# Stacking the real and imaginary halves of the inverse transform on the partitions in a Hyena layer

### What does this kernel compute?

```python
def hyena_mixer(u, conv_w, conv_b, h_fwd, h_bwd, bias):
    uc = depthwise_conv(u, conv_w, conv_b, 1, 1).astype(F32)
    L = uc.shape[1]                       # 4096
    x0, x1, v = jnp.split(uc, 3, axis=-1)
    z = v * x1
    filt_circ = jnp.concatenate([h_fwd, jnp.zeros((1, D_C), F32), h_bwd[1:][::-1]], axis=0)
    zf = jnp.fft.rfft(z, n=2 * L, axis=1)
    hf = jnp.fft.rfft(filt_circ, n=2 * L, axis=0)
    y = jnp.fft.irfft(zf * hf[None], n=2 * L, axis=1)[:, :L] + z * bias.astype(F32)
    return (y * x0).astype(u.dtype)
```

### What was edited?

The product spectrum is written twice in stage 2: `Y1` holds (real, imaginary) and `Y2` holds (-imaginary, real), each as 128 columns per channel. GpSimd still writes `Y1`; VectorE writes `Y2` with two further operations per step. In stage 3 a channel takes two matmuls with 128 columns each, `Y1` by the cosine half and `Y2` by the sine half of `g1b`, and their result has the real part on partitions 0 to 63 and the imaginary part on partitions 64 to 127. A PSUM bank then holds four channels and not two, so there are 16 evictions of 128x512 per group and not 32 of 64x512. In stage 4 the 64 + 64 rows are contracted by one matmul with `irs`, which holds `ir` above `ii`.

```diff
--- before.py
+++ after.py
@@ -1221,8 +1221,7 @@
         mc = sb("mc", [128, 64, 128], BF16)
         ms = sb("ms", [128, 64, 128], BF16)
         msn = sb("msn", [128, 64, 128], BF16)
-        ir = sb("ir", [64, 128, 32], BF16)
-        ii = sb("ii", [64, 128, 32], BF16)
+        irs = sb("irs", [128, 128, 32], BF16)
         cst = sb("cst", [128, 768], F32)
         e1b = sb("e1b", [64, 128], BF16)
         g1b = sb("g1b", [128, 256], BF16)
@@ -1231,7 +1230,8 @@
         BIG = sb("BIG", [128, 16384], BF16)
         ZZ = sb("ZZ", [64, 2, 8192], BF16)
         Hs = sb("Hs", [128, 3, 2, 2, 64], F32)
-        Y = sb("Y", [128, 2, 64, 64], BF16)
+        Y1 = sb("Y1", [128, 64, 2, 64], BF16)
+        Y2 = sb("Y2", [128, 64, 2, 64], BF16)
         zg = sb("zg", [128, L], BF16)
         x0g = sb("x0g", [128, L], BF16)
         yc = sb("yc", [128, 2, L], BF16)
@@ -1246,8 +1246,8 @@
         P.dma("sp", mc[:].rearrange("p a b -> p (a b)"), T["mcb"], writes=[r_m])
         P.dma("sp", ms[:].rearrange("p a b -> p (a b)"), T["msb"], writes=[r_m])
         P.dma("sp", msn[:].rearrange("p a b -> p (a b)"), T["msnb"], writes=[r_m])
-        P.dma("sp", ir[:].rearrange("p a b -> p (a b)"), T["irb"], writes=[r_m])
-        P.dma("sp", ii[:].rearrange("p a b -> p (a b)"), T["iib"], writes=[r_m])
+        P.dma("sp", irs[0:64, :, :].rearrange("p a b -> p (a b)"), T["irb"], writes=[r_m])
+        P.dma("sp", irs[64:128, :, :].rearrange("p a b -> p (a b)"), T["iib"], writes=[r_m])
         P.dma("sp", cst[0:64, 0:128], T["e1"], writes=[r_c])
         P.dma("sp", cst[:, 128:384], T["g1"], writes=[r_c])
         P.dma("sp", cst[:, 384:640], T["g2"], writes=[r_c])
@@ -1259,7 +1259,8 @@
         Zh = ZZ[0:64, 0, :].rearrange("p (c b) -> p c b", b=128)
         Zz = ZZ[0:32, 1, :].rearrange("p (c b) -> p c b", b=128)
         A = BIG[:, :].rearrange("p (r k s c) -> p r k s c", r=2, k=64, s=2)
-        Bv = BIG[0:64, :].rearrange("p (r n c) -> p r n c", r=2, n=128)
+        Bst = BIG[:, 0:8192].rearrange("p (n c) -> p n c", n=128)
+        r_Y2 = Res("Y2")
         r_zh, r_zz, r_big, r_Y, r_zg, r_x0g = Res("zh"), Res("zz"), Res("big"), Res("Y"), Res("zg"), Res("x0g")
         r_lo = r_hi = r_big
         r_yc = [Res("yc0"), Res("yc1")]
@@ -1307,23 +1308,29 @@
                      writes=[tr_])
                 P.tt("dve", tb, xz, Hs[:, hj, :, 1:2, :].broadcast_to([128, 2, 2, 64]), ALU.mult, reads=[r, hr],
                      writes=[tr_])
-                P.tt("pool", Y[:, 0, :, ks].rearrange("p c k -> p k c"), ta[:, :, 0, :], tb[:, :, 1, :], ALU.subtract,
+                P.tt("pool", Y1[:, :, 0, ks].rearrange("p c k -> p k c"), ta[:, :, 0, :], tb[:, :, 1, :], ALU.subtract,
                      reads=[tr_], writes=[r_Y])
-                P.tt("pool", Y[:, 1, :, ks].rearrange("p c k -> p k c"), tb[:, :, 0, :], ta[:, :, 1, :], ALU.add,
+                P.tt("pool", Y1[:, :, 1, ks].rearrange("p c k -> p k c"), tb[:, :, 0, :], ta[:, :, 1, :], ALU.add,
                      reads=[tr_], writes=[r_Y])
+                P.tt("dve", Y2[:, :, 1, ks].rearrange("p c k -> p k c"), ta[:, :, 0, :], tb[:, :, 1, :], ALU.subtract,
+                     reads=[tr_], writes=[r_Y2])
+                P.stt(Y2[:, :, 0, ks].rearrange("p c k -> p k c"), tb[:, :, 0, :], -1.0, ta[:, :, 1, :], ALU.mult,
+                      ALU.subtract, reads=[tr_], writes=[r_Y2])
             P.dma("sp", zg[hp:hp + 64, :], T["zx"][0, c0:c0 + 64, :], writes=[r_zg])
             P.dma("sp", x0g[hp:hp + 64, :], T["zx"][1, c0:c0 + 64, :], writes=[r_x0g])
-            for c2 in range(32):
+            for c4 in range(16):
                 j, r = pb_r.next()
-                for cc in range(2):
-                    c = c2 * 2 + cc
-                    o = pb[0:64, j, cc * 256:(cc + 1) * 256]
-                    P.mm(o, Y[:, 0, c, :], g1b[:], start=True, stop=False, reads=[r_Y, r_c], writes=[r])
-                    P.mm(o, Y[:, 1, c, :], g2b[:], start=False, stop=True, reads=[r_Y, r_c], writes=[r])
+                for cc in range(4):
+                    c = c4 * 4 + cc
+                    o = pb[:, j, cc * 128:(cc + 1) * 128]
+                    P.mm(o, Y1[:, c, :, :].rearrange("p r k -> p (r k)"), g1b[:, 0:128], start=True, stop=False,
+                         reads=[r_Y, r_c], writes=[r])
+                    P.mm(o, Y2[:, c, :, :].rearrange("p r k -> p (r k)"), g1b[:, 128:256], start=False, stop=True,
+                         reads=[r_Y2, r_c], writes=[r])
                 eng = "act" if ecnt[0] % 4 else "dve"
                 ecnt[0] += 1
-                P.cp(eng, Bv[:, :, :, c2 * 2:c2 * 2 + 2], pb[0:64, j, :].rearrange("p (c r n) -> p r n c", c=2, r=2),
-                     reads=[r], writes=[r_lo, r_hi])
+                P.cp(eng, Bst[:, :, c4 * 4:c4 * 4 + 4], pb[:, j, :].rearrange("p (c n) -> p n c", c=4),
+                     reads=[r], writes=[r_big])
             zv = zg[hp:hp + 64, :].rearrange("p (a b) -> p b a", b=128)
             xv = x0g[hp:hp + 64, :].rearrange("p (a b) -> p b a", b=128)
             yv = yc[hp:hp + 64, ctile, :].rearrange("p (a b) -> p b a", b=128)
@@ -1333,8 +1340,7 @@
                 for nn in range(16):
                     nb = nq * 16 + nn
                     o = pb[hp:hp + 64, j, nn * 32:(nn + 1) * 32]
-                    P.mm(o, Bv[:, 0, nb, :], ir[:, nb, :], start=True, stop=False, reads=[r_lo, r_hi, r_m], writes=[r])
-                    P.mm(o, Bv[:, 1, nb, :], ii[:, nb, :], start=False, stop=True, reads=[r_lo, r_hi, r_m], writes=[r])
+                    P.mm(o, Bst[:, nb, :], irs[:, nb, :], start=True, stop=True, reads=[r_big, r_m], writes=[r])
                 gj, gr = gt_r.next()
                 gv = gt[hp:hp + 64, gj, :].rearrange("p (b a) -> p b a", a=32)
                 P.stt(gv, zv[:, nq * 16:(nq + 1) * 16, :], bias, pb[hp:hp + 64, j, :].rearrange("p (b a) -> p b a", a=32),
```

### Where does the old version spend its time?

The page is one execution under the profiler, slowest core; times in us unless marked ns, Lnnn a source line. Parts: engine busy times, 40 slices in busy tenths (PEclk is TensorE's granted clock), DMA queues, the critical chain, the costliest instruction groups (busy, mean ns, idle before and its releaser), DMA issues. The chain is left out here.

```text
span 6690.4 us, 71090 instructions; the slowest of 8 cores (6668.0 to 6690.4 us)
## 1 busy us (share of the span) xinstructions
PE 4000.2 (60%) x21736; PEld 1952.5 (29%) x21736; DVE 2292.8 (34%) x3342; ACT 2218.1 (33%) x3391; POOL 1036.4 (15%) x1350
## 2 busy tenths in 40 slices
PE   0783114454564468999968621254545536699999
PEld 0340001112454223444424200021134423244444
DVE  4213455441445322121212145554324452222222
ACT  2435414333333442121224543243323325322221
POOL 0120031001423100010102201300023411000010
PEclk9995555565565679999979855555555558899999
DMA  2541020123000773111134310202321029510101
GB/s 78 179 157 56 25 90 13 65 82 113 17 17 10 221 260 103 57 38 54 41 130 173 115 52 22 81 1 92 108 61 32 7 70 302 189 60 32 63 32 51
DMA packets 212388, 560.13 MB, mean 84 GB/s; under 512 B 69614, under 2 KB 108654, under 8 KB 200558
## 3 DMA queue, kind: packets, MB, share of 16 engines
q1 hardware_dynamic: 158832, 368.90, 17.7%
q0 software_dynamic: 53184, 186.68, 7.2%
HBM read 355.23 MB, written 200.28 MB: 83 GB/s over the span
## 5 line engine op out<-in xcount | busy, mean ns | idle before, releaser
L174 PE MATMUL pup<-hc,wuP 128*128 128x512 bf16 x4096 | 900.1, 382 | 66.2 <-ACT rr L187 27.9
L174 PE MATMUL pdn<-wd,aT 128*128 128x512 bf16 x4096 | 896.0, 382 | 52.2 <-POOL aT L197 52.2
L187 ACT ACTIVATE rr<-pup 128x512 f32<-128x512 f32 x512 | 301.1, 595 | 898.4 <-PE pup L174 826.3
L174 PEld LDWEIGHTS pup<-hc,wuP 128*128 128x128 bf16 x4096 | 401.4, 98 | 562.1 <-issue 90.2
L174 PEld LDWEIGHTS pdn<-wd,aT 128*128 128x128 bf16 x4096 | 402.0, 98 | 546.2 <-issue 72.1
L174 PE MATMUL pmm<-hT,wi 128*128 128x512 bf16 x2048 | 475.8, 393 | 59.1 <-ACT hT L187 59.1
L197 POOL TENSOR_TENSOR Y<-tq 128x128 bf16<-128x128 f32 x512 | 392.7, 767 | 674.9 <-PE pb L174 439.9
L197 DVE TENSOR_TENSOR aT<-rr 128x512 bf16<-128x512 f32 x384 | 265.6, 692 | 640.4 <-ACT rr L187 584.2
L174 PE MATMUL pmm<-wo,yc 128*128 128x512 bf16 x1024 | 262.0, 415 | 220.2 <-DMA yc<-yT 178.3
L187 ACT ACTIVATE BIG<-pb 128x512 bf16<-128x512 f32 (+1 forms) x448 | 267.8, 598 | 308.6 <-PE pb L174 242.3
L197 DVE TENSOR_TENSOR tq<-pb,Hs 128x256 f32<-128x256 f32 x512 | 216.8, 425 | 402.3 <-PE pb L174 308.3
(11 more groups left out here) (176 smaller groups left out, 6284.7 us busy)
## 6 DMA issues: line engine op xcount, KB each, us to landing
xt<-x SPq DMA_DIRECT2D x64, 512.0 KB
stgw<-w_up SPq DMA_DIRECT2D x64, 512.0 KB
x<-x POOLq DMA_DIRECT2D x64, 512.0 KB, 8.2
stg<-w_down SPq DMA_DIRECT2D x64, 512.0 KB
x<-x SPq DMA_DIRECT2D x64, 512.0 KB
xt<-xs SPq DMA_DIRECT2D x64, 512.0 KB
pA<-ost POOLq DMA_DIRECT2D x96, 256.0 KB, 2.3
pC<-ost POOLq DMA_DIRECT2D x96, 256.0 KB, 2.9
```

The lines of the kernel that those rows point to most:

```text
L174: return self.op("pe", lambda e: e.matmul(out, lhsT, rhs, start=start, stop=stop), reads, writes)
L187: return self.op("act", lambda e: e.activation(out=out, in_=in_, func=func, **kw), reads, writes)
```

### What were the times without the change?

| what | value |
|---|---|
| time, median of 2 runs | 6839.08 us (6705.38 to 6972.79) |
| profiled execution, its own time | 6692.01 us |
| its span, slowest core (range of the 8) | 6690.4 us (6668.0 to 6690.4) |
| PE, PEld | 4000.2 us (60%), 1952.5 us (29%) |
| DVE, ACT, POOL | 2292.8 us (34%), 2218.1 us (33%), 1036.4 us (15%) |
| POOL `Y<-tq`, all 512 of both layers | 392.7 us busy |
| DVE `tq<-pb,Hs`, all 512 | 216.8 us busy |

### What was predicted before the run?

Bounds: GpSimd in stage 2, evictions in stage 3, VectorE's gating in stage 4, not matmul count. Saving 96 us and adding 85 us gave -11 us from some 6700: 6685 us, range 6595 to 6790 us.

### Did it help?

Change in run time: +0.88%.

| | before | after |
|---|---|---|
| median | 6780.42 us (26 runs) | 6908.27 us (27 runs) |
| lowest | 6698.97 us | 6769.71 us |
| ratio of like runs | | 1.0088 (95% interval 1.005 to 1.0126) |
| profiled execution, span | 6690.4 us | 6937.3 us |

The change makes the kernel slower by 0.9%, some 59 us of 6700 (0.0088 x 6700).

The account below looks back on a forecast made before the run.

Parts of the forecast that it names:

- forecast gain of 96 us: Stages 3 and 4: 12 us removed from the path in each of 8 groups, 96 us.
- strongest case for a slower kernel: Stage 2: new operations cost 0.77 us like GpSimd's, a step takes 2.8 us, 6860 us; slower by over 2%: 0.08.
- half of the evictions of stage 3: Stage 3: 16 evictions of 0.72 us removed, 11.5 us a group, less 0.5 us for matmuls at the lower clock.
- the first bank's lead in stage 4: Stage 4: only the first bank's lead leaves the path, 17/16 = 1 us a group.
- halving stage 4's matmuls: Stage 4: beyond the first bank's lead, the halving falls behind VectorE's eight gating pairs, 27 us, which hold PSUM banks.
- GpSimd paced stage 2 before: Stage 2: GpSimd's 64 operations set 1.82 us a step, 58.14 us in all; VectorE's multiplications need about 0.95 us.

### Why the forecast of no change was wrong

**The main cause.** The forecast was 6685 us against some 6700, no change. The two VectorE operations that write the second copy of the spectrum put down single 2-byte values 256 bytes apart. They take 0.73 us each for 128 elements and turn stage 2 (the forward step, multiplication and product), which GpSimd had paced at 1.82 us a step, into one that VectorE paces at 2.45 us: on average +19.6 us for each of 8 channel groups, +157 us. The restacked inverse gives back 12.4 us a group, 99 us. The difference is +58 us, and the kernel takes 1.0088 of the time before (1.005 to 1.0126), some 59 us more. With the two operations left out, it took 0.9862 of the time before; with the same two operations writing pairs of adjacent values into the same tile, the first took 0.30 us at the median, and the kernel 0.9878 of the time before. Contention with GpSimd is excluded: with GpSimd's own two operations left out, VectorE's still took 0.73 us and the kernel 6768 us.

**The step that failed: the price of the added operations.** The forecast named the mechanism (isolated 2-byte writes, VectorE passing GpSimd), but estimated 0.5 us an operation, with 0.1 us of wait before each, and a step of 2.15 us, +85 us in all. Measured: 0.73 us, 2.45 us, +157 us. It had the right row, the gating product that writes `yc` with the same stride: 2.59 us for 512 elements. It gave part of the excess to that operation's strided read, and gave it too much. A row of the kernel before that the forecast did not use, in the same view as the gating product's, bounds that part:

```profile
L204 DVE SCALAR_TENSOR_TENSOR gt<-zg,ppt,pb 64x512 f32<-64x512 bf16 x32 | 34.9, 1091 | 17.1 <-PE pb L174 17.1
```

It is the other gating operation: it reads bf16 with the same stride, but writes adjacent f32, and takes 1091 ns. A square of contiguous f32 into contiguous bf16 (the MLP's activation) takes 692 ns for as many elements in both kernels. So some 0.4 of the 1.9 us of excess can belong to the strided read (less, as far as this operation's other kind and its read of PSUM cost anything), and 1.5 us or 2.9 ns an element are left for the write. With 0.29 us for 128 contiguous elements (measured with adjacent writes; the line through 425 ns for 256 elements and 692 for 512 gives it too) I estimate from these rows 0.29 + 128 x 0.0029 = 0.67 us an operation. The forecast's own sum, with its 0.1 us of wait, would then have been 0.95 + 2 x 0.77 = 2.49 us a step and 0.67 x 256 - 96 = +76 us, a slower kernel. Had the whole excess been put on the write, (2592 - 692) / 512 = 3.7 ns an element, an operation would have come to 0.76 us. The measured excess is (0.73 - 0.29) / 128 = 3.4 ns an element. Reads of f32 that jump 512 bytes to and fro cost VectorE nearly nothing (0.297 us, against 0.293 with adjacent reads and writes); the strided bf16 read was not varied by itself.

The margin was thin. The forecast gain of 96 us allowed a step 96 / 256 = 0.38 us longer than 1.82, 2.20 us; the forecast stood at 2.15 and called it a tie, though its strongest case for a slower kernel priced an operation at 0.77 us, nearly what was measured. That case then overshot in the other term: it came to 2.8 us and 6860 us, while its own terms, 0.95 + 2 x (0.77 + 0.1), make 2.69 us and 6827 us. It added the operations in full, but an operation can start before the record of the one before it has ended. The two multiplications take 1.04 us up to the next start where the new operations are short, and the step with the slow ones is 2.45: 1.41 us for both (0.83 and 0.35 us from start to start, and 0.23 by which the multiplications behind them take longer), not 2 x 0.87.

**Right: the size and place of the gain.** 96 us were forecast, half of the evictions of stage 3 (the first inverse step) and the first bank's lead in stage 4 (the second); 99 were measured. The evictions wait for one another at 0.72 us each, whoever does them, and halving their number brought the stretch from the end of stage 2 to the first gating operation from 27.2 to 14.4 us in the first group, 11.7 us of it up to the last eviction and 1.0 us behind it (from ScalarE's last eviction to the first gating operation 2.2 us before, 1.2 after, with the first bank's matmuls halved).

**Right: halving stage 4's matmuls is worth nothing more.** From the first gating operation to GpSimd's first operation of the next group it is 46.4 us before and 46.5 after, though TensorE is busy for 24.8 us and not 30.4. VectorE's eight pairs of gating operations, at 3.42 us a pair, hold the PSUM banks that the next group's first transform needs. It is the halved count of evictions that pays.

**Right: GpSimd paced stage 2 before.** Without the new operations the 64 GpSimd operations take 57.9 us again, though `Y1` has its rows 256 and not 128 bytes apart.

### What carries over to other kernels?

When operations are added to an engine that has slack, price them by the row of the same write pattern, per element, and compare the new step with the pace of the present limiter before counting the gain elsewhere: here some 0.6 us more in each of 256 steps, 157 us, ate 99 us of good work. Where a 2-byte result must be transposed on the way, order the loops so that the write puts down at least two neighbours and let the f32 read do the jumping; it is a change of one access pattern in each operation. Before halving matmuls, see whether TensorE, its evictions or the banks' readers set the stage.

### What did the runs show of the hardware?

- VectorE, f32 to bf16, 128 elements: 0.73 us with single 2-byte writes 256 bytes apart, 0.297 us with 4-byte pairs at that distance, 0.293 us with all of them adjacent. The Trainium skill, SBUF — State Buffer, section "Door 1: The DMA port swizzle", says that SBUF has lines of 16 bytes and that at least two hits in a line are needed for full rate. For writes the runs agree: two hits suffice. For VectorE's f32 reads they do not: with reads that change the line at every element an operation took 0.297 us, against 0.293 us with adjacent ones.
- VectorE and GpSimd beside each other, both with two SBUF inputs: 0.73 us with GpSimd busy and 0.73 us with it idle, while GpSimd's own operation took 789 ns on average in the changed kernel (median 772), 764 with VectorE's two left out, 783 with them writing pairs and 766 with them writing adjacent elements. The Trainium skill, GPSIMD Engine Reference, section "Key points", expects contention for such operations; here VectorE shows none, and GpSimd up to 3% (789 against 764 ns), which depends on VectorE's access pattern (783 against 766).
- Weights read with a stride of 128 bytes loaded in 160 ns (median over both operands, half of the loads strided), against 98 ns with both operands adjacent; the stage was not longer for it.
